# Chunk inverses on four quarters of the array, and a reordered recurrence, in a two-layer hybrid decoder on eight cores

## The chip, the cores and the metric

One Trainium2 chip; the kernel runs on its 8 cores. The metric is the device time of one execution in microseconds, that of the slowest core. Engines are called PE (TensorE), PEld (its weight loads), DVE (VectorE), ACT (ScalarE) and POOL (GpSimd), as in the profile. Every operand here is 32 bits wide. A product of plain float32 operands is two instructions on PE, so a stage written as 16 products shows as 32 loads and 32 matmuls.

## The reference, cut to what matters

Layer 0 has a gated linear attention (GLA) and an RWKV-7 time mixing beside each other, layer 1 a sliding-window attention. The change is in RWKV's and GLA's part of layer 0.

```
def rwkv7_scan(r, decay, k, v, a_vec, b_vec):      # state S (B,H,Nv,Nk)
    def step(S, inp):
        r_t, w_t, k_t, v_t, a_t, b_t = inp
        sa = einsum('bhvk,bhk->bhv', S, a_t)
        S = S * w_t + sa[..., None] * b_t + v_t[..., None] * k_t
        return S, einsum('bhvk,bhk->bhv', S, r_t)
...
    o_b = o_b + jnp.sum(r * k * r_k, axis=-1, keepdims=True) * v
```

GLA: `S_t = diag(exp(g_t)) S_{t-1} + k_t^T v_t; o_t = q_t S_t`, then `o * rsqrt(mean(o*o)) * gla_norm_w`, times `silu(gate)`.

The kernel computes RWKV in 16 chunks (NC) of 64 tokens (C): within a chunk, the step-by-step form is a triangular system, whose 64 x 64 inverse is made for each head and chunk. Only the last 256 tokens (TAIL) are needed behind the recurrence, so outputs are made for the last 4 chunks (TAILS) alone.

## The kernel before, in words

Four pairs of heads (PAIRS) lie in the 128 partitions, the even head of a pair in partitions 0 to 63, the odd one in 64 to 127.

**Diagonal blocks** (`diagonal_blocks`, L485; products at L493). Inside the projections of layer 0, PE makes A B for each chunk and head, 64 x 64, in two halves of 8 chunks, each 64 products (128 instructions), head h from rows h to columns h. DVE copies the 16 x 16 diagonal blocks out (`diagonal_entries`, L779, L784) and inverts them with vector operations into XB.

**Inversion** (`invert_chunks`, L847 to L1089). Sixteen chunks in 8 rounds of two (STREAMS), each chunk with buffers and PSUM banks of its own. A stage makes 8 products for a chunk (`product`, L893, L897): four pairs, two heads, head h from the rows of half h to the columns of half h. In a round PE runs, each for both chunks, u0 (A B times the turned block inverses), half of a_prod of the next round (128 wide: A K and A B), xt1, turn (A turned by the identity), u1, y (128 wide), the other half of a_prod, and w. Only w (L932, L942) sends the rows of each half to the columns of both halves: four quarters of the array. ACT copies AB, XT1, the turned A and Y out of PSUM (L1048, L1059, L1053, L1064), DVE joins M0 and M1 (L986), takes L (L976), sets X0 and its transpose (L962, L969), and the two share W (L1069, L993). In rounds 1 to 3 DVE also makes the suffix of GLA's decays (L998, L1001) and scales GLA's keys (L1007). Each engine's list is written by hand; semaphores count chunks.

**Recurrence** (`run_chunks`, L1092 to L1528). One list of stages for each engine, steps -1 to 16, one RWKV chunk a step; in each step an engine takes the stages that are due, in the order of its tuple. POOL multiplies K and B by the chunk's decay (`decay_kb`, L1192) and at the end multiplies the tail's R by K (L1216). PE makes u (L1224), turns, the state product (L1224), GLA's tiles (L1277, L1279) and their sums (L1287) in the first six steps; from step 6 on GLA's tail: `attend_gla` (L1304, L1309), `products_gla`, `turn_gla_output` (L1343), and R's products (`r_products`, L1354). DVE decays and adds the state (`decay` L1390, `state` L1398), keeps GLA's tile (`keep_gla_tile`, L1403, L1404), norms GLA's output (L1432, L1434), keeps the R products (L1447) and gates (L1441). From step 12 PE also runs the first half of the output projection (`project_gla`, L1366). The turned GLA output lies in the upper half of the attention's bank (BANK_A); so the attention of tile j waits for the gate of tile j-2:

```
            def attend_gla(j):
                after(pe, "gs_set", 1)
                after(pe, "g_att_kept", j)
                after(pe, "g_gated", j - 1)
```

Of the kernel before, what the change touches and what calls it, by code (L numbers as in the profile page):

```python
# [25 lines left out]
P = 128  # L26
# [70 lines left out]
def trunk(nc, x, xres, w0t, wup, gkup, wout0, w1t, wv1, bv1, wout1, par, bout1, fnorm, ident_d, bdones_d,  # L97
          upward_d, scan_d, strict_d, own_d, joint_d, cos_d, sin_d, band_d, out):
    root = ExitStack()
    with root:  # L100
# [39 lines left out]
        with layer0:  # L140
# [37 lines left out]
            with inverting:  # L178
                invert_chunks(nc, sb, sem, inverting, PS, A0, BK, XB, WS, QK[:, 1], GG, small, ident, strict, (joint, own), joint_in,
                              run_tables, run_tables_in)  # L180
# [64 lines left out]
def project0(nc, sem, chain, PS, psum, x, XR, HNH, HNL, WR, WH, WL, RAW, gk_sb, scanm, A0, RT, BK, VT, QK, GV, SG, G, GG, XB, small, ident,  # L245
# [81 lines left out]
    with nc.Block() as block:  # L327
# [46 lines left out]
        def _(pe):  # L374
# [110 lines left out]
            def diagonal_blocks(half):  # L485
# [3 lines left out]
                for c in range(half * NC // 2, (half + 1) * NC // 2):  # L489
                    bank, first = divmod(c * PAIRS * C - half * 4 * HB, HB)  # L490
                    for q in range(PAIRS):
                        for _, rows in halves():
                            last = pe.matmul(psum[rows, 4 + bank, first + q * C:first + (q + 1) * C], A0[rows, q, c * C:(c + 1) * C],  # L493
                                             BK[rows, 1, q, c * C:(c + 1) * C], start=True, stop=True)
# [169 lines left out]
        def _(dve):  # L664
# [114 lines left out]
            def diagonal_entries(half):  # L779

                dve.wait_ge(a_prod, half + 1)
# [65 lines left out]
def invert_chunks(nc, sb, sem, ctx, PS, A0, BK, XB, WS, GK, GG, small, ident, strict, masks, joint_in, next_tables, next_tables_in):  # L847

# [3 lines left out]
    ROUNDS = NC // STREAMS  # L859
    both = range(STREAMS)  # L860
    joint, own = masks

    def buf(name, n=STREAMS):
        return [sb(f"{name}I{u}", [P, PAIRS, C], ctx=ctx) for u in range(n)]

    AB, X0, XT0, XT1, M0, M1 = (buf(n) for n in ("AB", "X0", "XT0", "XT1", "M0", "M1"))
    L, Y = ([sb(f"{n}I{u}", [P, PAIRS, 2, C], ctx=ctx) for u in both] for n in ("L", "Y"))

    names = ("zeroed units_set a_prod ab_kept l_kept x0_set xt0_set u0_prod m0_kept at_prod "
             "at_kept xt1_prod xt1_kept u1_prod m1_kept y_prod y_kept w_prod w_kept w_kept_odd suffix")  # L870
    s = {n: sem("i_" + n) for n in names.split()}

    def flat(b):
        return b[:].rearrange("p q t -> p (q t)")
# [6 lines left out]
    def half_bank(bank):  # L881
        return PS[bank][:, 0:PAIRS * C]

    BANK_U, BANK_Y, BANK_A, BANK_W = ([i, i + 1] for i in range(0, 8, 2))
    with nc.Block() as block:  # L885
# [4 lines left out]

        @block.tensor
        def _(pe):
            def product(bank, lhs, rhs, done, n=C):  # L893

                for q in range(PAIRS):
                    for h, rows in halves():
                        last = pe.matmul(PS[bank][rows, q * n:(q + 1) * n], lhs(q, rows), rhs(q, rows), start=True, stop=True)  # L897
                last.then_inc(s[done], 1)

            def a_prod(c):  # L900

                after(pe, "ab_kept", c - 1)
                after(pe, "l_kept", c - 1)
                product(BANK_A[c % 2], lambda q, rows: A0[rows, q, cols(c)], lambda q, rows: BK[rows, :, q, cols(c)], "a_prod", 2 * C)

            def u0(c):
                after(pe, "xt0_set", c + 1)
                after(pe, "ab_kept", c + 1)
                after(pe, "m1_kept", c - 1)
                product(BANK_U[c % 2], lambda q, rows: AB[c % 2][rows, q], lambda q, rows: XT0[c % 2][rows, q], "u0_prod")  # L910

            def turn_a(c):

                after(pe, "w_kept", c // STREAMS)
                after(pe, "w_kept_odd", c // STREAMS)
                product(BANK_W[c % 2], lambda q, rows: A0[rows, q, cols(c)], lambda q, rows: ident[rows, rows], "at_prod")

            def xt1(c):
                after(pe, "m0_kept", c + 1)
                after(pe, "y_kept", c - 1)  # L920
                product(BANK_Y[c % 2], lambda q, rows: X0[c % 2][rows, q], lambda q, rows: M0[c % 2][rows, q], "xt1_prod")
# [1252 lines left out]
```

## Time and profile before

| what | value |
|---|---|
| median of three runs | 549.16 us (548.24 to 550.02) |
| the profiled execution | 549.17 us |
| its span on the slowest core (core 2) | 547.4 us (all cores 545.0 to 547.4) |
| PE busy in the span | 496.3 us, 91% |
| DVE, ACT, POOL busy | 355.8, 274.0, 116.4 us |
| mean granted clock of the cores | 0.974 to 0.980 |
| where the three parts lie | diagonal blocks 184.8 to 196, inversion 278.9 to 349.8, recurrence 349.8 to 438.8 |

How to read it: the views are those of core 2. A timeline row has the start, the duration of a merged run of like instructions, engine, line, operation, output<-input and count; what stands in brackets is the engine's idle time ahead of it and who ended it. The granted clock is a share of PE's full 2.4 GHz; it has two levels, 1.00 and 0.50, so a number between them is a stretch with both. A matmul's end is modelled, so the distance between the starts of stages tells more of PE's rate than a duration.

### The profile page before, as it was taken

To read this page: it belongs to the slowest core of one execution; us is meant where nothing else is said; L and a number is where in the kernel's file an instruction comes from. 1 tells how busy PE (TensorE), PEld (TensorE's weight loads), DVE (VectorE), ACT (ScalarE), POOL (GpSimd) and SP (SyncE) were. 2 spreads that over 40 slices of the span, in tenths; PEclk is the share of its full clock that TensorE was granted. 3 is DMA by queue.
4 is the path that set the end of the run, shared out by engine and by line. 5 is a ranking of instruction groups with operands and counts; after the bars stand their busy time and mean duration, and the time that the engine had idled before them with its cause. 6 is when DMAs were issued, how large, how long until landed. Compare 5 with 4: busy or idle time off the path is not lost. (4 is left out here: it accounts for less than half of the span.)

```text
span 547.4 us, 12872 instructions; the slowest of 8 cores (545.0 to 547.4 us)
## 1 busy us (share of the span) xinstructions
PE 496.3 (91%) x5392; PEld 411.5 (75%) x5392; DVE 355.8 (65%) x719; ACT 274.0 (50%) x513; POOL 116.4 (21%) x107
## 2 busy tenths in 40 slices
PE   0989987999999999999989999788987998999995
PEld 0889765778787778888879999677774654898883
DVE  1654738694966699999945765467674267484462
ACT  3856946677858254631154445566763342213332
POOL 1401000000002331431300000487432000724501
PEclk9999989899999999999999999999987999999999
DMA  8902121222213421221000000350000079578301
GB/s 221 305 2 61 27 67 38 78 78 51 67 38 78 116 79 38 78 77 49 0 5 5 4 4 5 108 205 1 2 2 1 1 222 317 120 232 262 119 1 38
DMA packets 11433, 43.84 MB, mean 80 GB/s; under 512 B 1936, under 2 KB 3056, under 8 KB 10864
## 3 DMA queue, kind: packets, MB, share of 16 engines
q1 hardware_dynamic: 11376, 43.02, 26.0%
q8 instruction: 43, 0.70, 0.5%
q14 instruction: 14, 0.11, 0.1%
HBM read 42.49 MB, written 0.52 MB: 79 GB/s over the span
## 5 line engine op out<-in xcount | busy, mean ns | idle before, releaser
L238 PE MATMUL ps<-HNH,WH 128*128 128x512 f32 (+2 forms) x208 | 69.9, 355 | 6.5 <-ACT VQ L564 6.5
L238 PE MATMUL ps<-HNL,WH 128*128 128x512 f32 (+2 forms) x208 | 68.5, 348 | 0.0
L229 PE MATMUL ps<-HNH,WH 128*128 128x512 f32 (+2 forms) x176 | 62.5, 355 | 0.0
L229 PE MATMUL ps<-HNH,WL 128*128 128x512 f32 (+2 forms) x176 | 61.3, 348 | 0.0
L229 PE MATMUL ps<-HNL,WH 128*128 128x512 f32 (+2 forms) x176 | 61.2, 348 | 0.0
L1192 POOL TENSOR_TENSOR KBG<-BK,G 64x256 f32<-64x256 f32 x60 | 37.4, 642 | 101.9 <-POOLq L885 82.8
L238 PEld LDWEIGHTS ps<-HNH,WH 128*128 128x128 f32 x208 | 40.9, 196 | 16.5 <-issue 10.9
L238 PEld LDWEIGHTS ps<-HNL,WH 128*128 128x128 f32 x208 | 40.9, 197 | 4.6
L241 PE MATMUL ps<-HNH,WL 128*128 128x512 f32 (+2 forms) x208 | 40.3, 336 | 0.0
L229 PEld LDWEIGHTS ps<-HNH,WH 128*128 128x128 f32 x176 | 33.8, 192 | 5.8 <-issue 2.0
L229 PEld LDWEIGHTS ps<-HNL,WH 128*128 128x128 f32 x176 | 33.8, 192 | 4.2
L229 PEld LDWEIGHTS ps<-HNH,WL 128*128 128x128 f32 x176 | 33.9, 192 | 3.9
L241 PEld LDWEIGHTS ps<-HNH,WL 128*128 128x128 f32 x208 | 32.9, 189 | 4.1
L365 POOL TENSOR_TENSOR WL<-WR,WH 128x1024 fp32r<-128x1024 f32 x8 | 20.3, 2542 | 44.9 <-PE ps L229 39.3
L365 POOL TENSOR_TENSOR WL<-SG,WH 128x1024 fp32r<-128x1024 f32 x1 | 2.4, 2377 | 123.4 <-PE ps L229 123.4
L562 ACT ACTIVATE RAW<-ps,par 128x512 f32<-128x512 f32 (+1 forms) x22 | 14.2, 647 | 25.5 <-PE ps L229 25.5
L1398 DVE TENSOR_TENSOR VSU<-VQ,ps 64x256 f32<-64x256 f32 x30 | 12.5, 418 | 21.6 <-PE ps L1224 21.4
L1479 ACT ACTIVATE VSU<-ps 64x256 f32<-64x256 f32 x32 | 12.1, 379 | 28.5 <-PE ps L1224 28.2
L383 PE MATMUL ps<-ident,BK 128*128 128x128 f32 x64 | 10.8, 317 | 15.7 <-DVE BK L670 15.3
L817 DVE TENSOR_TENSOR VQ<-VQ 128x480 f32<-128x480 f32 (+14 forms) x30 | 23.8, 793 | 1.0
L1783 POOL CAST WO1H<-BK 128x1024 fp32r<-128x1024 f32 x8 | 8.5, 1062 | 72.4 <-POOLq L1551 54.6
L365 POOL TENSOR_TENSOR WL<-RAW,WH 128x1024 fp32r<-128x1024 f32 x6 | 15.2, 2530 | 34.7 <-PE ps L229 25.0
(304 smaller groups left out, 1175.3 us busy)
## 6 DMA issues: line engine op xcount, KB each, us to landing
WR<-in_w0t SPq DMA_DIRECT2D x15, 512.0 KB, 3.6
GV<-in_w1t SPq DMA_DIRECT2D x10, 512.0 KB, 5.4
BK<-in_x SPq DMA_DIRECT2D x8, 512.0 KB, 12.0
A<-in_w0t SPq DMA_DIRECT2D x8, 512.0 KB, 3.7
WO<-in_wout SPq DMA_DIRECT2D x1, 4096.0 KB, 17.5
BK<-in_wout SPq DMA_DIRECT2D x1, 4096.0 KB, 24.0
W1B<-in_w1t SPq DMA_DIRECT2D x8, 512.0 KB, 5.6
RAW<-in_w0t SPq DMA_DIRECT2D x6, 512.0 KB, 3.6
```

The costliest lines, as they stand in the source:

```text
L229: last = pe.matmul(out, a, b, start=(k == 0 and i == 0), stop=(k == n - 1 and i == 2))
L238: pe.matmul(out, ah, b, start=(k == 0 and i == 0), stop=False)
L241: last = pe.matmul(out, lows(k)[0], highs(k)[1], start=False, stop=(k == n - 1))
L365: ins = pool.tensor_tensor(WL[:, n % 2], landing(n), WH[:, n % 3].bitcast(F), ALU.subtract)
L383: last = pe.transpose(PS[4 + g % 4][:, j * P:(j + 1) * P], XR[:, 2 * i + j, k * P:(k + 1) * P], ident[:])
L562: act.activation(RAW[:, n % 2, c0 + 1:c0 + 1 + width], bank[:, 0:width], ACT.Copy, scale=mu)
L817: link(dve.tensor_tensor(step[:, :, :, 0:r], step[:, :, :, 0:r], x[:, :, :, r:r + 1].to_broadcast([P, 2, NC, r]), ALU.mult))
L1192: ins = pool.tensor_tensor(KBG[d % 2][rows, :, at_half, :], BK[rows, i, :, cols(d)], G[rows, :, d:d + 1].to_broadcast([C, PAIRS, C]), ALU. ...
L1398: ins = dve.tensor_tensor(of_parity(VS[(c + 1) % 2][rows], e), SD[rows], by_pair(BANK_S, rows), ALU.add)
L1479: ins = act.activation(of_parity(VU[c % 2][rows], e), by_pair(BANK_U, rows), ACT.Copy)
L1783: pool.tensor_copy(high[:, k, :], raw[:, k, :]).then_inc(wo1_split, 1)
```

## The change

Three things. (1) Inversion: the two chunks of a round share each buffer, copy and semaphore; the copies are twice as wide and half as many. The odd chunk of a round has its heads exchanged between the partition halves in AB, X0, XT0, XT1, M0; a_prod, turn, u1 and y exchange (`crossed`), alternating between the chunks, so that the four quarters are used in turn; u0 and xt1 do not (`straight`). PE's list is shifted: u0 of the next round stands between y and w, xt1, turn and the a_prod of the round after that behind w. AB and L have two buffers, the others one. POOL sets the units of M1. (2) Diagonal blocks: the odd chunks come after the even ones and are exchanged; between the two PE waits for its own last product. (3) Recurrence: DVE's `keep_gla_tile` goes ahead of `decay`; the turned output goes to the bank of the R products, with the waits that this moves; PE's `attend_gla` goes ahead of `r_products`; POOL's R K product waits for the last GLA norm. The number of products on PE is the same.

```
+                chunks = range(half * NC // 2, (half + 1) * NC // 2)
+                for c in (*chunks[0::2], *chunks[1::2]):
+                    if c == chunks[1]:
+                        last.then_inc(a_prod, 1)
+                        pe.wait_ge(a_prod, 2 * half + 1)
...
+                            out = slice((h + c) % 2 * C, ((h + c) % 2 + 1) * C)
...
+            def straight(bank, lhs, rhs, done):
+
+                for u in both:
+                    for q in range(PAIRS):
+                        for _, rows in halves():
+                            last = pe.matmul(psum[rows, bank + u, q * C:(q + 1) * C], lhs(u, q, rows), rhs(u, q, rows), start=True, stop=True)
...
+            def crossed(bank, lhs, rhs, done, n=C, pairs=range(PAIRS)):
+
+                for i, q in enumerate(pairs):
+                    for u in both:
...
+                            out = slice((h + u) % 2 * C, ((h + u) % 2 + 1) * C)
+                            last = pe.matmul(psum[out, bank + u, i * n:(i + 1) * n], lhs(u, q, rows), rhs(u, q, rows), start=True, stop=True)
...
+            def u0(r):
+
+                after(pe, "xt0_set", r + 1)
+                after(pe, "ab_kept", r + 1)
+                after(pe, "y_kept", 2 * r - 1)
+                straight(BANK_Y, lambda u, q, rows: AB[r % 2][rows, u, q], lambda u, q, rows: XT0[rows, u, q], "u0_prod")
...
+                for g, bank in enumerate((BANK_Y, BANK_U)):
+                    crossed(bank, lambda u, q, rows: XT1[rows, u, q], lambda u, q, rows: L[r % 2][rows, u, q], "y_prod", 2 * C,
+                            range(g * PAIRS // 2, (g + 1) * PAIRS // 2))
...
+            a_prod(0)
+            u0(0)
+            xt1(0)
+            turn_a(0)
+            a_prod(1)
             for r in range(ROUNDS):
...
+                u1(r)
+                y(r)
+                if r + 1 < ROUNDS:
+                    u0(r + 1)
+                w(r)
+                if r + 1 < ROUNDS:
+                    xt1(r + 1)
+                    turn_a(r + 1)
+                if r + 2 < ROUNDS:
+                    a_prod(r + 2)
...
+            set_x0(0)
+            keep_l(0)
+            after(dve, "units_m0", 1)
+            join_m0(0)
+            set_x0(1)
+            after(dve, "units_m1", 1)
             for r in range(ROUNDS):
...
+                join_m1(r)
+                if r + 1 < ROUNDS:
+                    keep_l(r + 1)
+                    join_m0(r + 1)
+                keep_w_odd(r)
+                if r + 2 < ROUNDS:
+                    set_x0(r + 2)
                 if r == 1:
                     decay_suffix()
...
+            keep_ab(0)
+            keep_xt1(0)
+            keep_at(0)
             for r in range(ROUNDS):
...
+                if r + 1 < ROUNDS:
+                    keep_ab(r + 1)
+                keep_y(r)
+                keep_w_even(r)
+                if r + 1 < ROUNDS:
+                    keep_xt1(r + 1)
+                    keep_at(r + 1)
...
             pool.wait_ge(s["staged_r"], TAILS)
+            after(pool, "g_norm", TAILS)
             pool.tensor_tensor(RT[:], RT[:], BK[:, 0, :, T0:T], ALU.mult).then_inc(s["rk"], 1)
...
                 after(pe, "g_att_kept", j)
-                after(pe, "g_gated", j - 1)
...
                 after(pe, "g_norm", j + 1)
-                after(pe, "g_att_kept", min(j + 2, TAILS))
+                after(pe, "ar_kept", j + 1)
                 after(pe, "g_gated", j)
                 for q in R2:
-                    last = pe.transpose(PS[BANK_A][:, (GP + q) * P:(GP + q + 1) * P], GO[:, q], ident[:])
+                    last = pe.transpose(PS[BANK_R][:, q * P:(q + 1) * P], GO[:, q], ident[:])
...
                 after(pe, "ar_kept", j)
+                after(pe, "g_gated", j)
                 for h in R8:
...
-                        (products_gla, g - 1, TAILS), (turn_gla_output, g - 2, LAST), (r_products, r if r != 2 else -1, TAILS),
-                        (attend_gla, g, TAILS),
+                        (products_gla, g - 1, TAILS), (turn_gla_output, g - 2, LAST),
+                        (attend_gla, g, TAILS), (r_products, r if r != 2 else -1, TAILS),
...
-                        (norm_gla, LAST if g - 2 == LAST else -1, TAILS), (decay, c + 1, NC - 1),
+                        (norm_gla, LAST if g - 2 == LAST else -1, TAILS),
+                        (keep_gla_tile, c + 1, TILES), (decay, c + 1, NC - 1),
...
-                        (keep_gla_tile, c + 1, TILES), (keep_gla_state, c - TILES + 1, 1),
```

## Rows read from the trace of the kernel before

**Rows 1.** The page: busy time, share and instructions of PE.
```profile
PE 496.3 (91%) x5392; PEld 411.5 (75%) x5392; DVE 355.8 (65%) x719; ACT 274.0 (50%) x513; POOL 116.4 (21%) x107
```
**Rows 2.** Windows (stretch, length, busy of each engine, clock, DMA): inversion, one round.
```profile
278.90:349.80 70.90, 67.05 (x2048) 65.96 (x2049) 42.08 (x104) 35.28 (x81) 0.00 (x0) 1.00 0.02 4
...
290.84:299.00 8.16, 8.16 (x272) 8.16 (x263) 4.83 (x12) 3.99 (x9) 0.00 (x0) 1.00 0.02 5
```
**Rows 3.** Timeline of PE's weight loads in one round of the inversion.
```profile
327.46 1.04 PEld L897 LDWEIGHTS ps<-ident,A 64*64 64x64 f32 x32
328.39 1.05 PEld L897 LDWEIGHTS ps<-XT1I,ABI 64*64 64x64 f32 x32
329.32 1.76 PEld L897 LDWEIGHTS ps<-LI,XT1I 64*64 64x64 f32 x32
331.02 0.93 PEld L897 LDWEIGHTS ps<-BK,A 64*64 64x64 f32 x16
331.82 1.17 PEld L942 LDWEIGHTS ps<-M1I,YI 64*64 64x64 f32 x64
332.88 0.75 PEld L897 LDWEIGHTS ps<-XT0I,ABI 64*64 64x64 f32 x22
```
**Rows 4.** Timeline: products on four row strips.
```profile
109.87 0.71 PE L439 MATMUL ps<-GV,SG 32*128 32x256 f32 x8
```
**Rows 5.** Timeline: the inversion's last y and w.
```profile
345.36 1.76 PEld L897 LDWEIGHTS ps<-LI,XT1I 64*64 64x64 f32 x32
...
346.52 0.60 ACT L1064 ACTIVATE YI<-ps 128x512 f32<-128x512 f32 x1 [1.42 <-PE ps L897]
...
347.40 0.60 ACT L1064 ACTIVATE YI<-ps 128x512 f32<-128x512 f32 x1 [0.28 <-PE ps L897]
348.05 0.56 PEld L942 LDWEIGHTS ps<-M1I,YI 64*64 64x64 f32 x32 [0.32 <-ACT YI L1064]
```
**Rows 6.** Groups by line and form (busy us, mean ns), DVE, 184 to 200 us.
```profile
L784 DVE COPY_PREDICATED RAW<-par,ps 128x512 f32<-128x512 int32 x8 | 5.9, 743 | 5.1 <-PE ps L493 4.9
```
**Rows 7.** Timeline: the suffix of GLA's decays.
```profile
299.41 2.15 DVE L1001 TENSOR_TENSOR small<-small,GG 128x2 f32<-128x2 f32 x11
```
**Rows 8.** Timeline: a half of the diagonal blocks.
```profile
184.75 3.81 PEld L493 LDWEIGHTS ps<-BK,A 64*64 64x64 f32 x128 [0.44 <-issue]
```
**Rows 9.** Timeline: three waits of PE in the recurrence.
```profile
372.75 0.44 PE L1287 MATMUL ps<-VTOK,KTOK 128*64 128x128 f32 x4 [1.07 <-DVE VTOK L1404]
...
393.36 0.45 PE L1304 MATMUL ps<-VQ 64*64 64x64 f32 x8 [0.74 <-DVE SG L1441]
...
400.68 0.45 PE L1304 MATMUL ps<-VQ 64*64 64x64 f32 x8 [1.82 <-DVE SG L1441]
```
**Rows 10.** One line's instructions: duration ns min/median/max, for L1434 and L1390.
```profile
L1434 DVE TENSOR_SCALAR KTOK<-KTOK,small x8: 277/490/2367, 389.9 to 412.0; 128x128 f32<-128x128 f32 x8
...
L1390 DVE TENSOR_TENSOR VQ<-VSU,G x30: 409/422/801, 350.6 to 427.5; 64x256 f32<-64x256 f32 x30
```
**Rows 11.** Timeline: from the last norm to the projection.
```profile
411.84 2.57 DVE L1434 TENSOR_SCALAR KTOK<-KTOK,small 128x128 f32<-128x128 f32 x2
...
411.94 2.39 POOL L1216 TENSOR_TENSOR RT<-RT,BK 128x1024 f32<-128x1024 f32 x1
...
415.21 0.69 DVE L1447 TENSOR_TENSOR WS<-ps,upward 128x512 f32<-128x512 f32 x1
...
416.44 6.39 PE L1366 MATMUL ps<-WO,SG 128*128 128x512 f32 x8 [0.67 <-DVE SG L1441]
```
**Rows 12.** Windows of the recurrence (columns as in rows 2).
```profile
364.00:368.00 4.00, 3.06 (x51) 2.61 (x52) 2.83 (x8) 1.85 (x5) 2.83 (x6) 1.00 0.04 12
...
396.00:400.00 4.00, 2.72 (x48) 2.06 (x44) 2.73 (x7) 2.74 (x9) 2.22 (x4) 1.00 0.00 0
400.00:404.00 4.00, 3.32 (x50) 2.84 (x51) 1.88 (x6) 2.07 (x8) 0.49 (x1) 0.68 0.02 4
...
416.00:420.00 4.00, 3.56 (x5) 1.52 (x6) 1.88 (x5) 0.00 (x0) 0.00 (x0) 0.50 0.01 4
```

More of the change, by code:

```diff
@@ L779, in diagonal_entries @@
             def diagonal_entries(half):
-                dve.wait_ge(a_prod, half + 1)
+                dve.wait_ge(a_prod, 2 * half + 2)
                 a = psum[:, 4:8, :].rearrange("p k n -> p (k n)").rearrange("p (n b s) -> p n b s", b=BLOCKS, s=B)
@@ L889, in _ @@
                 sp.dma_start(dst, src).then_inc(next_tables_in, 16)
+        @block.gpsimd
+        def _(pool):
+            for _, rows in halves():
+                ins = pool.tensor_copy(M1[rows].rearrange("p u q t -> p (u q) t"),
+                                       ident[rows, rows].unsqueeze(1).to_broadcast([C, STREAMS * PAIRS, C]))
+            ins.then_inc(s["units_m1"], 1)
         @block.tensor
         def _(pe):
[L893 to L897, printed above, removed]
-                last.then_inc(s[done], 1)
@@ L900, in a_prod @@
[L900 to L921, printed above, removed]
-            def u1(c):
-                after(pe, "xt1_kept", c + 1)
-                product(BANK_U[c % 2], lambda q, rows: AB[c % 2][rows, q], lambda q, rows: XT1[c % 2][rows, q], "u1_prod")
@@ L946, in _ @@
-            for c in both:
-                a_prod(c)
-            for r in range(ROUNDS):
-                now = [STREAMS * r + u for u in both]
-                coming = [c + STREAMS for c in now if c + STREAMS < NC]
-                for stage, chunks in ((u0, now), (a_prod, coming[:1]), (xt1, now), (turn_a, now), (u1, now), (y, now),
-                                      (a_prod, coming[1:]), (w, now)):
-                    for c in chunks:
-                        stage(c)
+            def straight(bank, lhs, rhs, done):
+                for u in both:
+                    for q in range(PAIRS):
+                        for _, rows in halves():
+                            last = pe.matmul(psum[rows, bank + u, q * C:(q + 1) * C], lhs(u, q, rows), rhs(u, q, rows), start=True, stop=True)
+                last.then_inc(s[done], 1)
@@ new lines, in u0, with xt1 @@
+            def u0(r):
[3 more added lines that the diff above has]
+                straight(BANK_Y, lambda u, q, rows: AB[r % 2][rows, u, q], lambda u, q, rows: XT0[rows, u, q], "u0_prod")
+            def xt1(r):
+                after(pe, "m0_kept", r + 1)
+                after(pe, "y_kept", 2 * r)
+                straight(BANK_U, lambda u, q, rows: X0[rows, u, q], lambda u, q, rows: M0[rows, u, q], "xt1_prod")
@@ new lines, in w @@
+            def w(r):
+                after(pe, "m1_kept", r + 1)
+                after(pe, "y_kept", 2 * r + 2)
+                for u in both:
+                    for q in range(PAIRS):
+                        for i in range(2):
+                            for h, rows in halves():
+                                out = slice((h + i) % 2 * C, ((h + i) % 2 + 1) * C)
+                                last = pe.matmul(psum[out, BANK_W + h, (u * PAIRS + q) * C:(u * PAIRS + q + 1) * C],
+                                                 Y[rows, u, q, 1 - i], M1[rows, u, q], start=True, stop=True)
+                last.then_inc(s["w_prod"], 1)
```

211 lines of the change are left out of this document (91 added, 120 removed).

## The prediction, made before the change was run

> **What bounds the kernel now.** I read the page first: TensorE (PE) is busy for 91% of the span [rows 1], so I look for stretches where the diff shortens PE's work or its waits. Three are touched. In the inversion (70.9 us) PE is busy 67.05 us, VectorE 42.08, ScalarE 35.28; one full round of two chunks takes 8.16 us and PE is busy for all of it [rows 2]. So a round costs what PE's stages cost, and the reader should see which stages run at which rate [rows 3]: 32 loads (with their products) of a straight 64-wide stage take 0.93 us (328.39 less 327.46), 29 ns each; 32 of the straight 128-wide y take 1.70 us, 53 ns each; but the 64 of w, which already sends each half of the rows to both halves of the columns, take 1.06 us, 16.6 ns each. Two quarters of the array are used by the first two, four by w.
>
> **Inversion, a round.** Before: u0, xt1, turn and u1 straight, two halves of a_prod, y, w: 8.2 us. After, the number of products is the same. Straight stay u0 and xt1, 2 x 0.93 = 1.86. Crossed, 64-wide, are turn and u1: 32 x 16.6 ns = 0.53 each, 1.06. Crossed and 128-wide are y and a_prod. No row shows this shape on four quarters: it costs 0.85 if the array's work halves and 1.70 if nothing is gained. I take 0.85, because w is the same instruction at half the width, and because eight 256-wide products, each on one of four strips of 32 rows, end within 0.71 us [rows 4], 0.09 us each, while a 128-wide one on two quarters takes 0.053 at half the width: four share the array there; both ends are kept for the range. With w, 1.06, the sum is 1.86 + 1.06 + 1.70 + 1.06 = 5.68.
>
> Then the waits. A copy now serves both chunks. y is made in two parts; u0 of the next round follows it and needs the first part copied out of its bank. At the end of the inversion [rows 5] half of y is 0.85 us long (345.36 to 346.21), ScalarE starts 0.31 later (346.52), copies for 0.60, and PE goes on 0.05 after a copy (347.40 + 0.60, then 348.05). So u0 starts 0.43 + 0.31 + 0.60 + 0.05 = 1.39 after y's start where y itself ends at 0.85: a wait of 0.54 each round, new. Next, xt1 needs M0, which VectorE joins after u0: 0.27 + 0.74 (a predicated copy 512 wide, [rows 6]) + 0.05 = 1.06, exactly what w takes meanwhile, so it is free, with no slack: any excess is exposed. The copy of XT1 (0.3 + 0.6) lies under turn and a_prod (1.38). Round: 5.68 + 0.54 = **6.2 us**. ScalarE has six copies, 3.6 us; VectorE six of about 0.72, 4.3 us: both fit.
>
> **Inversion, whole.** To the first y: a_prod 0.85, then u0, which waits for VectorE's clear, X0 and its transpose (1.9 in all), 0.93, join 1.06, xt1 0.93, turn 0.53, a_prod 0.85, u1 0.53: 6.7. Seven rounds, 43.4. The suffix of decays (2.15 us of small VectorE operations) now stands ahead of a join with some 1.1 us of slack: 1.0 [rows 7]. The last round has no a_prod: -0.3. From the last y: 0.43 + 0.31 + two copies 1.20 + 0.05, w 1.06, 0.27, copy 0.69: 4.0. Sum 54.8, with the 0.3 of handover 55.1, against 70.9: **-15.8**. GpSimd sets M1 in an interval in which it did nothing; its result is wanted 7 us later, no cost.
>
> **Diagonal blocks.** Each half is 128 loads in 3.81 us [rows 8] and stays so: the even chunks all go straight, then the odd ones all crossed, so four quarters are never in use together. New is PE's wait for its own last product between them, 0.3 us (as behind y, [rows 5]), twice, in a stretch where PE never idles: **+0.6**. Behind that wait stand the odd chunks and the next weight tile. If the chip drained there anyway it would be 0.
>
> **Recurrence.** (a) The tile copy goes ahead of the state's decay. In two steps, eight microseconds apart, PE waits for VTOK, 1.07 us in the second of them (372.75) [rows 9]; after, the copy is done earlier and the decay has slack until the next state: -2.1 for the two. (b) Attention no longer waits for the gate: 0.74 at 393.36 and 1.82 at 400.68 go [rows 9], -2.6. (c) But R's products now wait for the gate (they share its bank): between 0 and 1.2, the turn and the gate of one tile by (e), and I take 0.7, once. (d) The turned output waits for the kept R products. At tile 2 that is state, decay and that copy behind the norm: 0.84 + 0.84 + 0.69 = +2.4 [rows 10, 11], exposed, since the next u stands behind it on PE. (e) The product R K, 2.39 us on GpSimd, starts at 411.94, and VectorE's second scaling of the norm (2.37 us, where 0.28 is the least of the eight) stands still until it ends [rows 10, 11]. The change puts it behind the norm. I hold that this only moves the block: the next on VectorE is the decay, two operations that also read only SBUF and last 0.42 each, up to 0.80 where shorter work of GpSimd meets them [rows 10]; the first passes, the second meets the product. So norm 0.56, decay 0.42, product 2.39, the held operation's rest 0.3, copy 0.69, and by (d) only then the turn, 0.6 with the 0.31 behind it, and the gate, 0.54 (415.21 + 0.69 to 416.44): 5.5 from the norm to the projection instead of 4.6 (411.84 to 416.44): +0.9 [rows 11]. Sum -2.1 - 2.6 + 0.7 + 2.4 + 0.9 = **-0.7**. The granted clock falls where PE has waited (0.68 in 400 to 404 after PE was busy 2.72 of 4 us; 0.50, that is 1.2 GHz, in 416 to 420) [rows 12]; I keep those costs, as waits of the same size remain in both places, and hold 1.7 us either way for one more or less (4 us at 0.68 lose 1.3, 4 us at 0.50 lose 2). The Trainium skill (GPSIMD Engine Reference, Key points) says that GpSimd contends with VectorE's instructions in a two-port mode or with two SBUF inputs. By that rule the decay, which has two, is held as the scaling is; the row of the decay agrees with its 0.80, and without the hold (e) would be -1.5.
>
> **Sum.** 549.17 (the profiled execution: its span 547.4 and 1.8 around it; the median of the three runs is 549.16) - 15.8 + 0.6 - 0.7 = **533.3 us**.
>
> **Rivals.** R1: the crossed 128-wide stages gain nothing. Then y and a_prod cost 1.70 each, the wait behind y vanishes under it, a round is 7.4, eight times +1.16: 542.6. For it: no row has this shape. Against: w and [rows 4]. 8%. R2: the crossed 64-wide stages gain nothing in their new places, bound 0.93 each: +0.4 twice in eight rounds, 539.7. Against it stands w itself, 16.6 ns. 3%. The Trainium skill (TensorE: Matmul & The Clock Gate, "Wait — 56ns, not 53.3ns?") says that matmuls never start closer than about 25 ns; an estimate from it is 0.80 a stage and 537.6 us. Here the row of w disagrees, and the row decides. R3: copies set the round. The joins have no slack; if join and first copy each expose 0.5 us more, a round is 7.2 and the time 541.3. Against: 4.3 of 6.2 us busy. 7%. The Trainium skill (TensorEngine Tiling (Array Packing), PSUM Bottleneck) warns of just this, that the copy out of PSUM may become the bound once TensorE is faster. R4: in the recurrence the new waits (c) and (d) outweigh (a) and (b), with one more fall of the clock: +4, 537.3. 6%. R5, slower: PE's new waits in the inversion bring the clock down to 1.2 GHz. Each round so run adds 5.7 us, so from the third round on the gain is gone (15.9 / 5.7 = 2.8); all eight give 578. For it: the clock did fall after 2.72 of 4 us busy. Against: it held 1.00 at 3.06 of 4 us in 364 to 368 [rows 12], and a new round is busy 5.68 of 6.2. 3%. R6: the edit does not do what it says in (e): the product could start before the decay's first half or after its second; then (e) is -1.5 to +1.5, inside the range.
>
> **How the numbers follow.** My forecast has 73%. A difference of 0.3% is about what a measurement of this kernel can tell. The range takes the forecast's own bounds: below, the diagonal wait 0, (e) without the block -2.4 and a little less of the low clock: 530.0. Above, 1.7 for a fall of the clock in the waits at the inversion's start, 0.1 longer joins (0.8), 1.7 and 1.1 in the recurrence: 538.6, which takes in R4. R1, R3 and most of R2 lie above and are left out with R5. Faster 0.96 (all but R5 and 1% unforeseen), same 0.01, slower 0.03.
>
> **What would show it.** In the new profile: a round of 6.2 us with 0.5 us of PE idle before u0, released by ScalarE's Y; 32 loads of y and of a_prod in 0.85 us; the inversion's clock at 1.00; a short PE gap in the middle of each group of diagonal blocks; no VTOK wait and no gate wait before the attention, but one of over 2 us before the turned output, released by the kept R products; one decay operation of over 2 us beside R K. Wrong would be y's loads at 53 ns (R1), waits for M0I or XT1I above 0.3 us in every round (R3), or a clock under 1.00 there (R5).

## The result, and the profile after

The changed kernel takes 543.05 us (median of 4 runs, 542.98 to 544.34), the kernel before 548.97 beside it (548.24 to 550.02): a ratio of 0.9896, 95% interval 0.9878 to 0.9915. It is faster by 6 us; the forecast was 533.3, in a range of 530.0 to 538.6, a gain of 16. The sign was right, the size was not, and the time lies outside the range. Some executions ran in a slower state of the chip, in which the cores of one die show a lower clock; all times and ratios here leave them out.

The profiled execution took 543.07 us; its slowest core is core 5, span 541.3. The page's line of busy times, which answers to [rows 1]:

```profile
PE 481.6 (89%) x5392; PEld 394.6 (73%) x5392; DVE 350.8 (65%) x678; ACT 267.4 (49%) x483; POOL 117.3 (22%) x109
```

PE has lost 14.7 us of busy time for as many instructions, and its share of the span has fallen: work became shorter and idle time took part of the room. Where, the windows tell (columns as in [rows 2]). First the inversion of core 1 and the ten microseconds in which it starts, then the same of core 5:

```profile
278.40:341.60 63.20, 50.68 (x2048) 46.49 (x2048) 37.79 (x63) 28.94 (x50) 1.21 (x2) 1.00 0.02 5
281.00:291.00 10.00, 8.47 (x344) 7.93 (x344) 6.00 (x9) 3.89 (x7) 0.00 (x0) 1.00 0.01 3
```

```profile
279.20:346.30 67.10, 53.32 (x2048) 49.11 (x2048) 37.81 (x63) 29.05 (x50) 1.22 (x2) 0.95 0.02 5
281.00:291.00 10.00, 7.86 (x199) 7.46 (x201) 4.84 (x8) 2.85 (x6) 0.00 (x0) 0.66 0.01 2
```

Two things are to be seen. The inversion took 70.9 us before, and PE was busy for 67 of them [rows 2]; now it takes 63.2 where the clock holds, and PE is idle for 12.5 of them. The forecast had 55.1. And on core 5 the granted clock is 0.66 in these ten microseconds, a stretch with both of its levels, 1.2 and 2.4 GHz. Six of eight cores show this fall, cores 1 and 6 do not. Inversions by core: 66.1, 63.3, 66.1, 66.0, 66.7, 67.1, 64.6, 67.2; mean 65.9.

The idle time has an odd place. PE's weight loads in a round of core 1 (the timeline, which answers to [rows 3]):

```profile
294.30 0.77 PEld L920 LDWEIGHTS ps<-XT0I,AB0I 64*64 64x64 f32 x22 [0.57 <-issue]
295.59 0.36 PEld L920 LDWEIGHTS ps<-XT0I,AB0I 64*64 64x64 f32 x9 [0.52 <-issue]
...
295.87 1.07 PEld L981 LDWEIGHTS ps<-M1I,YI 64*64 64x64 f32 x63
296.99 1.01 PEld L920 LDWEIGHTS ps<-M0I,X0I 64*64 64x64 f32 x32
297.86 0.48 PEld L929 LDWEIGHTS ps<-ident,A 64*64 64x64 f32 x21
299.54 0.25 PEld L929 LDWEIGHTS ps<-ident,A 64*64 64x64 f32 x10 [1.20 <-issue]
...
302.51 0.65 PEld L920 LDWEIGHTS ps<-XT0I,AB1I 64*64 64x64 f32 x19 [0.55 <-issue]
```

The 0.57 ahead of u0 (L920, XT0I) is the wait for ScalarE's Y that the forecast priced at 0.54. The others are new: 0.52 after 22 loads of that u0, 1.20 after 21 loads of the turned stage. No wait stands in the middle of a stage; nothing there depends on anything that its first product did not. From round to round the cut in the turned stage comes after 24, 21, 18, 15, 12, 9 and 6 loads: three loads and three products earlier each time. The cuts in u0, in the four rounds that have one, fit the same step: after 22, 19, 13 and 7. A round has 512 loads and products and some six other instructions, so a cut comes every 256 instructions. From one u0 to the next 8.21 us go by here, 7.37 in the mean of this core's last six rounds, and 7.37 to 7.60 in the means of the eight cores.

In the diagonal blocks (core 2; answers to [rows 8]) a half is now two groups with a wait between:

```profile
182.03 1.94 PEld L498 LDWEIGHTS ps<-BK,A 64*64 64x64 f32 x64 [0.44 <-issue]
184.18 1.94 PEld L498 LDWEIGHTS ps<-BK,A 64*64 64x64 f32 x64 [0.20 <-PE ps L498]
```

4.09 us for 3.81, 0.28 a half, as forecast. The recurrence takes 84.5 to 86.9 us, mean 85.5, for 88.6 to 89.1. Core 2 from the third norm on, to be held against [rows 11]:

```profile
396.17 0.41 PE L1381 MATMUL ps<-ident,KTOK 128*128 128x128 f32 x2 [2.21 <-issue]
...
400.79 0.17 DVE L1471 RECIPROCAL small<-small 128x2 f32<-128x2 f32 x1 [0.96 <-ACT small L1556]
400.99 0.48 DVE L1473 TENSOR_SCALAR KTOK<-KTOK,small 128x128 f32<-128x128 f32 x2
401.39 2.89 DVE L1429 TENSOR_TENSOR VQ<-VSU,G 64x256 f32<-64x256 f32 x2
401.64 2.36 POOL L1255 TENSOR_TENSOR RT<-RT,BK 128x1024 f32<-128x1024 f32 x1 [0.82 <-DVE KTOK L1473]
...
405.11 0.41 PE L1381 MATMUL ps<-ident,KTOK 128*128 128x128 f32 x2 [3.75 <-issue]
...
406.43 2.08 PE L1405 MATMUL ps<-WO,SG 128*128 128x512 f32 x2
```

PE waits 2.21 us before the turned output, and the decay stands still beside GpSimd's R K product, 2.89 us for two; from the norm's scaling to the projection 5.44 us go by (400.99 to 406.43), where the kernel before took 4.60. The forecast had 2.4 and 5.5.

### The profile page after: what moved, and what is told of

Same layout as the page of the kernel before. It is cut to its first block and busy times, and to the rows that moved or that the text cites. A ratio compares the mean times of both kernels' runs of the same rounds, so it can differ in the third digit from the quotient of the medians.

```text
span 541.3 us, 12713 instructions; the slowest of 8 cores (535.3 to 541.3 us)
## 1 busy us (share of the span) xinstructions
PE 481.6 (89%) x5392; PEld 394.6 (73%) x5392; DVE 350.8 (65%) x678; ACT 267.4 (49%) x483; POOL 117.3 (22%) x109
## 5 line engine op out<-in xcount | busy, mean ns | idle before, releaser
L1230 POOL TENSOR_TENSOR KBG<-BK,G 64x256 f32<-64x256 f32 x60 | 37.1, 638 | 85.2 <-POOLq L900 65.9
L1437 DVE TENSOR_TENSOR VSU<-VQ,ps 64x256 f32<-64x256 f32 x30 | 12.5, 418 | 18.1 <-PE ps L1263 17.9
```

The source lines that it names most:

```text
L1230: ins = pool.tensor_tensor(KBG[d % 2][rows, :, at_half, :], BK[rows, i, :, cols(d)], G[rows, :, d:d + 1].to_broadcast([C, PAIRS, C]), ALU. ...
L1437: ins = dve.tensor_tensor(of_parity(VS[(c + 1) % 2][rows], e), SD[rows], by_pair(BANK_S, rows), ALU.add)
```

## The experiments

The theory formed from the round above, called S below: TensorE gets its instructions no faster than 256 in some 3.7 us, so a round of 518 instructions can't fall below 7.5 us whatever its products cost. Its rivals are A, by which a round is the sum of its stages and the lost time lies somewhere fixed, and C, by which the copies of ScalarE and VectorE set the round. Ratios are to the kernel before, run beside each; the changed kernel's is 0.9896.

**Crossing taken back.** Every crossed stage writes straight, in the inversion (shown) and in the diagonal blocks; order, copies and waits stay those of the change.

```diff
-                            out = slice((h + u) % 2 * C, ((h + u) % 2 + 1) * C)
+                            out = rows
```

> The changed kernel with the exchange alone undone: a_prod, turn, u1 and y go straight, on two quarters, copies and order stay; so does the wait inside the diagonal blocks. Theory S (TensorE's instructions arrive at a limited pace, about 3.7 us for each block of 256, so that a round of some 518 cannot be shorter than 7.5 us): the stages now need 4 x 0.93 + 2 x 1.70 + 1.06 = 8.2 us a round, more than delivery, so a round is 8.2, the gaps in the middle of stages vanish or stay under 0.3 us, and the time is 543.0 + 8 x 0.75 + 1.5 = 550 us. Theory C (the copies set the changed round): 8 x 0 to 0.3, 543 to 546 us.

Measured: 554.96 us, 1.0118 (1.0090 to 1.0146); inversion 76.8 to 78.7 us. So crossing is worth 12 us, more than the change as a whole. Without it the new inversion is 6 to 8 us longer than the old one: its rounds take 9.3 us, where the kernel before had 8.16. One round of core 5:

```profile
307.58 1.04 PEld L920 LDWEIGHTS ps<-XT0I,AB1I 64*64 64x64 f32 x32
308.49 1.06 PEld L981 LDWEIGHTS ps<-M1I,YI 64*64 64x64 f32 x64
309.59 1.01 PEld L920 LDWEIGHTS ps<-M0I,X0I 64*64 64x64 f32 x32
310.52 0.66 PEld L929 LDWEIGHTS ps<-ident,A 64*64 64x64 f32 x18
312.03 0.48 PEld L929 LDWEIGHTS ps<-ident,A 64*64 64x64 f32 x13 [0.85 <-issue]
```

Even here there is one stall a round, behind w, whose 128 instructions take 1.1 us, and xt1. The 256 instructions ahead of the stall (36 of the turned stage, 64 of xt1, 128 of w, 28 of u0, so from 308.1 to 311.2) took 3.1 us, and 3.9 with it. The slower half of the round shows none. Of the two expected times the 550 of S is the nearer, and 5 us short: the limit acts on each 256 instructions and not on the round's mean, so one fast stretch is enough for a stall. The most direct cut of the instruction count, three of the four pairs of the turned stage left out, has no measured time.

**Satisfied waits.** 32 waits of TensorE, all long fulfilled, behind w in every round, in the changed kernel and in the one before.

```diff
                 w(r)
+                for _ in range(32):
+                    after(pe, "a_prod", 1)
```

> The changed kernel with 32 more instructions in TensorE's list in each of 8 rounds, waits that are long satisfied, which give the array nothing to do. Theory S: each costs its delivery, 32 x 14.4 ns = 0.46 us a round, 3.7 us in all, 546.7 us. Theories P and C: nothing, or the same small price that the kernel before pays for the same waits.

> The kernel before with the same 32 satisfied waits in each round. Theory S: its round of 8.16 us leaves room for 8.16 / 3.7 x 256 = 565 instructions, and 518 + 32 are 550, so nothing or at most 0.3 us a round where the list has just been short: 549 to 551 us. If instead the waits cost their own time on TensorE, it is the same 3 to 4 us as in the changed kernel.

Measured: 552.73 us (1.0062, 1.0037 to 1.0086) and 561.16 (1.0221, 1.0194 to 1.0248), 9.7 us above the changed kernel and some 12 above the kernel before. Both numbers missed, as a fulfilled wait costs much more than its place in a stream of instructions. Core 2 of the changed kernel's run, then core 2 of the other:

```profile
309.40 1.04 PEld L920 LDWEIGHTS ps<-M0I,X0I 64*64 64x64 f32 x32 [1.53 <-issue]
310.31 0.60 PEld L929 LDWEIGHTS ps<-ident,A 64*64 64x64 f32 x32
```

```profile
301.31 1.04 PEld L897 LDWEIGHTS ps<-XT0I,ABI 64*64 64x64 f32 x32 [1.53 <-issue]
```

1.53 us for 32, 48 ns each, in both. In the changed kernel the turned stage behind it runs through its 32 loads: most of the stalls are gone, since the waits gave the instructions time to come. That the waits cost the changed kernel less agrees with S, but the test was too coarse to decide: the clock also fell within its inversion (0.94 to 0.97 in the mean behind the first 12 us), which it did on only three cores of the other.

**Half the columns.** From the second round on y and a_prod multiply 64 columns in place of 128. This leaves out half of two results, so the output isn't the reference's; the number of instructions stays.

```diff
-                            last = pe.matmul(psum[out, bank + u, i * n:(i + 1) * n], lhs(u, q, rows), rhs(u, q, rows), start=True, stop=True)
+                            last = pe.matmul(psum[out, bank + u, i * n + o:i * n + o + (w or n)], lhs(u, q, rows), rhs(u, q, rows), start=True, stop=True)
```

> The changed kernel (543.05 us), in which, from the second round on, the 128-column stages of the inversion multiply 64 columns only: the A products leave out their first factor (L keeps the first round's), the y products their second (half of Y is stale), so the output isn't the reference's. The number of TensorE's instructions is the same; a 32-load stage falls from 0.89 us towards the 0.53 us of the turned and u1 stages, 0.36 us each, twice a round over 7 rounds, 5.0 us of array time. Theory S (a round lasts as long as the delivery of its 518 instructions, some 3.75 us for each 256): nothing comes back, 543 us (541.5 to 544.5). Rival A (the round is the sum of its stages with a fixed loss somewhere): 538 us (537 to 539). Rival C (the copies of ScalarE and VectorE set the round): 543 too, which w_wide tells apart.

Measured: 543.19 us (0.9901, 0.9879 to 0.9924): nothing came back in the time. Core 3, at full clock, its inversion and a part of a round:

```profile
277.90:340.10 62.20, 45.85 (x2049) 42.24 (x2049) 37.68 (x63) 28.27 (x51) 1.23 (x3) 1.00 0.02 5
```

```profile
306.62 0.59 PEld L929 LDWEIGHTS ps<-L1I,XT1I 64*64 64x64 f32 x32
307.88 0.57 PEld L920 LDWEIGHTS ps<-XT0I,AB0I 64*64 64x64 f32 x16 [0.67 <-issue]
308.88 0.54 PEld L920 LDWEIGHTS ps<-XT0I,AB0I 64*64 64x64 f32 x16 [0.43 <-issue]
```

y's loads take 0.59 us where they took 0.90; PE is busy 4.8 us less than on core 1 above, and the inversion is 1.0 us shorter. Rival A falls; S and C stand. The round of this core is 7.16 us in the mean, 3.5 us for each 256 instructions, so the 3.7 of S is a typical figure and no firm floor.

**w with both factors at once.** Half as many products, with 128 columns of weights.

```diff
-                        for i in range(2):
-                            for h, rows in halves():
...
+                        for h, rows in halves():
+                            last = pe.matmul(psum[:, BANK_W + h, (u * PAIRS + q) * C:(u * PAIRS + q + 1) * C],
+                                             Y[rows, u, q].rearrange("p k t -> p (k t)"), M1[rows, u, q], start=True, stop=True)
```

> The changed kernel with the 32 products of w made as 16, each with both factors of Y as 128 columns of weights (y writes them in the right order), the output the same. A round has 64 instructions less, 454 for 518; the array time of w is the same or more (1.07 us). Theory S: a round falls from some 7.5 us to 454/256 x 3.75 = 6.65 us (the forecast's sum of stages and one wait, 6.2, lies under it), 0.85 x 7 = 6 us, 537 us (536 to 538.5). Rivals A and C: 543 us, as no stage and no copy is shorter.

Measured: 544.56 us (0.9912, 0.9884 to 0.9941), not 537. A round of core 0, the whole of it:

```profile
288.32 1.04 PEld L920 LDWEIGHTS ps<-XT0I,AB1I 64*64 64x64 f32 x32 [0.60 <-issue]
289.43 1.86 PEld L980 LDWEIGHTS ps<-M1I,YI 64*128 64x128 f32 x32
291.36 1.01 PEld L920 LDWEIGHTS ps<-M0I,X0I 64*64 64x64 f32 x32
292.24 0.60 PEld L929 LDWEIGHTS ps<-ident,A 64*64 64x64 f32 x32
292.71 0.90 PEld L929 LDWEIGHTS ps<-BK,A 64*64 64x64 f32 x32
293.52 0.66 PEld L929 LDWEIGHTS ps<-XT1I,AB1I 64*64 64x64 f32 x32
294.05 0.90 PEld L929 LDWEIGHTS ps<-L1I,XT1I 64*64 64x64 f32 x32
295.55 1.04 PEld L920 LDWEIGHTS ps<-XT0I,AB0I 64*64 64x64 f32 x32 [0.60 <-issue]
```

Not one stage is cut, in any round: with 454 instructions in 7.23 us the limit of S, 6.65, isn't reached. The time was lost elsewhere. First, w took 1.93 us (291.36 less 289.43) where it took 1.12, 58 ns for each load instead of 17. Second, the inversion did get shorter, 64.6 us in the mean of the cores for 65.9, but the recurrence behind it ran at a lower clock (0.90 to 0.93 in its first 50 us) and took 86.1 to 88.5 us for 84.5 to 86.9. So the expectation missed by its pricing of the wide product and by the clock behind it, and the same row tells what a round without stalls would cost with the narrow one: 7.23 - 0.81 = 6.4 us, the forecast's 6.2 within 0.2. C falls too: the copies are the same, and the one wait a round is 0.60 (a second, 0.41 for M1, stands in the one round that has the suffix of decays).

**Every second pair wide.** The same edit for odd pairs alone.

> The changed kernel with w as 128-column weights for every second pair only: 24 products for 32, 32 instructions less a round, at some 0.4 us more of array time (the wide ones take 58 ns for a load, the others 17). Theory S (a round is the longer of its stages, here 6.44 + 0.4 = 6.85 us, and of the delivery of its 486 instructions at 3.7 to 3.75 us for 256, 7.1 us): 7.1 for 7.5 us a round, 2.5 us less in seven rounds, 540.5 us (539.5 to 542 with the clock's scatter). Rival (the stalls in the middle of stages have another cause than the number of instructions, and the wide products add their time): 545 to 546 us.

Measured: 546.15 us (0.9946, 0.9926 to 0.9966), a miss in the number again. In the timeline w takes 2.61 us, more than all wide or all narrow (wide and narrow products alternate, and don't overlap well), the round 7.71, and no stage is cut. The rival named the time and S the picture; the price of the mixed w, put at 0.4 us and found at 1.5, was wrong.

**The delivery alone.** 16 turned stages of no use, on banks not yet in use, ahead of the inversion.

```diff
+            for _ in range(16):
+                for q in range(PAIRS):
+                    for u in both:
+                        for h, rows in halves():
...
+                            pe.matmul(psum[out, BANK_W + u, q * C:(q + 1) * C], A0[rows, q, chunk_cols(0, u)], ident[rows, rows],
+                                      start=True, stop=True)
             a_prod(0)
```

> The changed kernel with 16 turned stages of A (64x64 by 64 columns, on four quarters) of no use ahead of the inversion's first product: 1024 instructions of TensorE, waited for by none and writing what nobody reads; the output is the same. A turned stage without a stall took 0.53 us, 16.5 ns for a load and a product. Rival A (a fast stage costs what its array time is, and the stalls come from elsewhere): 8.5 us more, 551.5 us, with no stall in them. Theory S (256 instructions take some 3.7 us to be delivered, whatever they do): stalls in the middle of these stages at every 128 loads, 13 to 15 us more in all, 556.5 to 558 us, stalls ended some 1.4 us after each packet of the instruction queue.

Measured: 552.49 us (1.0057, 1.0038 to 1.0076). Core 3, the loads of these stages, and its inversion:

```profile
278.72 3.80 PEld L990 LDWEIGHTS ps<-ident,A 64*64 64x64 f32 x251 [0.90 <-issue]
283.90 1.95 PEld L990 LDWEIGHTS ps<-ident,A 64*64 64x64 f32 x128 [1.38 <-issue]
287.91 1.95 PEld L990 LDWEIGHTS ps<-ident,A 64*64 64x64 f32 x128 [2.05 <-issue]
291.91 0.14 PEld L990 LDWEIGHTS ps<-ident,A 64*64 64x64 f32 x3 [2.05 <-issue]
```

```profile
278.70:356.90 78.20, 59.10 (x2560) 54.49 (x2561) 37.95 (x63) 28.97 (x51) 1.22 (x2) 1.00 0.02 5
```

This is S with nothing around it. 251 loads and their products run through at 15 ns a pair, as some were already there; from then on exactly 128 loads and 128 products run in 1.95 us and PE stands for 2.05, waiting for nothing: 4.00 us for each 256. The packets of the instruction queue on this core (from the trace's DMA records, start and end in us of the span) fit in between:

```
281.30-282.44   285.65-286.57   289.55-290.45
```

Each stall ends 1.3 to 1.5 us behind the end of a packet, and each packet starts 1.6 to 1.8 us after the block before it was begun: one block is fetched while one runs. The page counts 43 such packets of 16 KB (0.70 MB) before and after the change, and 47 in this run: four more, for 1024 more instructions. The inversion with these stages is 15.0 us longer than core 1's above, for the array's 8.5. In the mean of the cores it is 11.5 longer and the run's time rose by 9.4 only, as the clock stayed at 1.00 at the start on all cores and the useless work covered the first waits; the expectation of the time left that out. By the time alone rival A, with 551.5, would have been the nearer; but it had no stalls, and the rows have them.

**The clock at the inversion's start.** Two ways: GpSimd's units later, so that VectorE's first copy has less beside it; and useless wide products in PE's two first waits. Theory K is that these two waits make the clock fall, and that the fall costs what the six cores lose.

```diff
         def _(pool):
+            after(pool, "xt0_set", 1)
```

```diff
             a_prod(0)
+            fill(4)
             u0(0)
+            fill(2)
             xt1(0)
```

> The changed kernel, in which GpSimd copies M1's units only once XT0 of the first round is there, instead of beside VectorE's first copy. That copy took 1.10 us where it stands alone at 0.6 to 0.7, and TensorE waited 1.76 us for XT0 before its first u0, after which the clock was granted at half on six of eight cores. Theory K (that contention is what makes the first wait long and the clock fall): the wait falls to 1.2 us or so and the clock stays, 539.5 to 541 us. Rival: the clock falls all the same, 542.5 us.

Measured: 542.66 us (0.9891, 0.9855 to 0.9926), no difference to be told from the change's own. The clock still fell on four cores of eight; the inversions had a mean of 64.4 us, 1.5 less than the change's, but the slowest took 67.1 as before.

> The changed kernel with products of no use (128x128 by 512 columns) in the two first waits of the inversion, 4 ahead of the first u0 (TensorE waited 1.76 us there) and 2 ahead of the first xt1 (1.08 us); the output is the same. Theory K (these two waits are what makes the clock fall to half at the start of the inversion, on six of eight cores of the changed kernel, which costs such a core 2.5 to 3 us: inversion 66.1 for 63.3 us): the granted clock stays 1.00 on all cores, the inversion takes 63 to 64.6 us everywhere, 540.5 us in all. Rival (the clock falls for another reason, or the useless products delay the real ones by what the clock gives): half clock on some cores still, 542.5 to 543.5 us.

Measured: 545.07 us (0.9927, 0.9905 to 0.9950). The windows of the first microseconds, core 4:

```profile
281.00:291.00 10.00, 9.62 (x211) 6.38 (x211) 4.52 (x7) 2.69 (x5) 0.00 (x0) 1.00 0.01 2
```

The clock is 1.00 there on every core, so those waits are what makes it fall; but the six products took longer than the waits, and the inversion 66.4 to 69.2 us. With one product in each wait, two in all (the expectation counts three, but the kernel has `fill(1)` twice):

> The changed kernel with 2 products of no use ahead of the first u0 and 1 ahead of the first xt1, in place of 4 and 2: in the run with 4 and 2 the clock stayed 1.00 on all eight cores, but they took 3.6 and 1.8 us where the waits were 1.76 and 1.08, and the inversion 66.4 us and more. At 0.86 us each these three fit into the waits. Theory K: clock 1.00 at the start of the inversion on all cores, inversion 63.3 to 65 us, 540.5 us (539.5 to 541.5). Rival (what is left of the idle time still lets the clock fall on some cores): 542 to 543.5 us.

Measured: 541.97 us (0.9865, 0.9836 to 0.9893), the interval overlapping with that of the change. Core 2, at 1.00 throughout:

```profile
278.80:345.60 66.80, 53.01 (x2052) 47.29 (x2053) 37.80 (x63) 28.98 (x51) 1.22 (x2) 1.00 0.02 4
```

The clock was kept everywhere, and the inversion's mean fell from 65.9 to 65.3 us only. Theory K is right on the cause and wrong on the worth: what the faster start gives, later stalls mostly take. With full clock on all cores the inversions still spread from 63.9 to 66.8 us, and they follow the distance between the packets of instructions: 3.73 us in the mean on the core with 63.9, 3.99 on that with 66.8. As a packet is only fetched once the block before is begun, this alone doesn't tell cause from effect, and why a core gets its blocks at one or the other pace, no run here tells.

**The recurrence of before** behind the new inversion.

> The new inversion and diagonal blocks with the recurrence of the kernel before. Theory Q (the recurrence's edits are worth 3 to 4 us, not the 0.7 of the forecast): 546 us (545.3 to 547.5), recurrence 88.7 to 89.1 us. Rival P (they are worth 0.7 us; the rest came with the clock, which the new inversion leaves higher): 543.7 us, recurrence 85 to 87 us.

Measured: 545.84 us (0.9936, 0.9919 to 0.9954). By the time Q is right: the edits bring 2 to 3 us. By the parts neither is. The mean recurrence of the cores is 88.9 us before, 86.9 with the new inversion alone, and 85.5 with the edits too: 2.0 us of the 3.4 came with what stands ahead of it, 1.4 with the edits. Its recurrences here last 83.7 to 90.1 us; the windows of core 7 and of core 1:

```profile
343.20:393.20 50.00, 41.30 (x710) 34.39 (x710) 36.36 (x81) 33.42 (x74) 35.28 (x57) 1.00 0.24 86
393.20:427.90 34.70, 30.45 (x446) 20.99 (x444) 16.96 (x37) 15.72 (x39) 7.42 (x9) 0.95 0.01 2
```

```profile
343.00:393.00 50.00, 43.20 (x692) 35.98 (x692) 34.43 (x75) 33.35 (x74) 34.40 (x57) 0.93 0.25 86
393.00:433.00 40.00, 34.07 (x460) 23.21 (x460) 19.14 (x43) 15.69 (x39) 7.46 (x9) 0.87 0.01 2
```

The same code takes 84.7 us with a clock of 1.00 and 0.95, and 90.0 with 0.93 and 0.87. The changed recurrence at 1.00 and 0.95 takes 84.5 (core 2):

```profile
342.90:392.90 50.00, 43.94 (x784) 37.13 (x786) 37.87 (x84) 35.93 (x83) 36.91 (x60) 1.00 0.25 87
392.90:427.40 34.50, 27.46 (x372) 18.19 (x369) 15.99 (x34) 12.93 (x31) 5.47 (x7) 0.95 0.01 1
```

So at this clock the edits are worth 0.2 us; at 0.93 and 0.91 they are worth 0.9 (87.1 on core 6 of this run, 86.2 on core 1 of the changed kernel). The rest is the clock: no core of the changed kernel is under 0.91 in the second part, where four are at 0.87 in this run and all eight were in the kernel before.

**R K at its place of before, and later still.**

```diff
-            after(pool, "g_norm", TAILS)
```

```diff
-            after(pool, "g_norm", TAILS)
+            after(pool, "decayed", NC - 2)
```

> The changed kernel without the wait that puts GpSimd's R K product behind the norms (its place is that of the kernel before). The forecast put this move at +0.9 us. Waiting longer still (the last but one decay) gave 3.0 us. Theory (what costs is GpSimd's 2.4 us lying on VectorE's last decays, and the early place avoids that too): 540.5 to 542.2 us. Rival (the early place holds up the copies or norms ahead and is no better): 543 to 544 us.

> The changed kernel, in which GpSimd's R K product waits for the last but one decay of the state instead of the norms, so that it no longer holds VectorE's last decay up (2.9 us for two, of which one took 2.47 beside GpSimd's 2.36 us). Theory (this block of VectorE is on the path to the output projection): 1.5 to 2 us less, 541.3 us. Rival (the path goes over GpSimd, whose product now comes later and is waited for instead): 543 to 544 us.

Measured: 542.48 us (0.9882, 0.9866 to 0.9899) at the old place, and 540.05 (0.9840, 0.9820 to 0.9859) behind the decay. The late one, core 3:

```profile
404.16 0.17 DVE L1471 RECIPROCAL small<-small 128x2 f32<-128x2 f32 x1 [0.96 <-ACT small L1556]
404.36 0.48 DVE L1473 TENSOR_SCALAR KTOK<-KTOK,small 128x128 f32<-128x128 f32 x2
404.76 0.84 DVE L1429 TENSOR_TENSOR VQ<-VSU,G 64x256 f32<-64x256 f32 x2
405.63 0.69 DVE L1486 TENSOR_TENSOR WS<-ps,upward 128x512 f32<-128x512 f32 x1
...
407.50 0.67 PE L1405 MATMUL ps<-WO,SG 128*128 128x512 f32 x1
```

The decay takes 0.84 us for 2.89, and scaling to projection 3.14 us (404.36 to 407.50) for 5.44. The change's move of R K shifted the block from the norm to the decay, and gained nothing that can be told from noise; a place behind both gains 3 us, 2.3 of them between these two rows.

**Both together.** The late R K with the two useless products, and the same with late units. (Both kernels have `fill(1)` twice; the expectations speak of 2 and 1 in the first and of 1 and 1 in the second.)

> The changed kernel with the late R K product of GpSimd (3.0 us gained alone) and the 2 and 1 products of no use in the inversion's first waits. If both act on their own: 540.05 less 2 to 2.5, 537.8 us (537 to 539). If the clock merely falls elsewhere later: 540 us.

> As the one before, but with M1's units late on GpSimd (the first wait 0.4 us shorter) and 1 and 1 products of no use. 0.4 us less than it if the clock holds, 537.4 us; 540 us if the idle time that is left makes the clock fall.

Measured: 537.55 us (0.9785, 0.9758 to 0.9811) and 538.63 (0.9805, 0.9784 to 0.9825), not to be told apart. Both beat both kernels, by 10 to 11 and by 4 to 6 us; the late R K gives most of it.

## Why the prediction missed

**The inversion, -15.8: the mis-sized step.** "Round: 5.68 + 0.54 = 6.2 us" was the sum of PE's stages and one wait. Its terms hold: the wait is 0.57 to 0.60; a 128-wide crossed stage 0.82 to 0.87 from start to start (0.85 taken, which settles R1), a 64-wide one 0.47 to 0.52 (R2 falls); the joins fit beside w. A round without stalls is 6.4 us. What the step left out is that a round is also 518 instructions, which have to be delivered. The kernel before was near the limit unseen, 8.16 us for 518, 4.0 for each 256; the forecast asked for 256 in 3.1. It came out at 7.37 us a round on core 1, at full clock. Of the 8.2 us by which that core's 63.3 exceeds the forecast's 55.1, 7.0 are the eleven stalls in the middle of stages; 0.7 lies ahead of the first y, as the first u0 began 2.66 us behind a_prod for 1.9. The rest is the 0.2 a round, less what the suffix of decays did not cost: it was put at 1.0, and where the stalls are absent, with w wide, PE waits 0.41 for it.

**The clock at its start.** The forecast put 1.7 us for a fall into its upper end and not into the sum. It fell on six cores, and these need 66.0 to 67.2 where the two others took 63.3 and 64.6. R5, the clock at 1.2 GHz through the rounds, did not come: 1.00 from 12 us after the inversion's start on, on all cores.

**Diagonal blocks, +0.6:** 0.28 a half, right.

**The recurrence, -0.7:** its waits went and came where they were told: (a) the changed copy of VTOK no longer holds PE up, (b) nor does the gate hold the attention, (c) the R products wait for the gate, 1.2 us in one place where 0.7 was taken, (d) 2.21 us for 2.4, (e) 5.44 for 5.5, and its price without the hold, -1.5, is what the late R K shows (3.14 for 4.60). At an equal clock they sum to -0.2 to -0.9. The mean over the cores is -3.4, the difference being the clock, which the forecast had kept as it was: so the near hit of the steps hides a term, 2.5 to 3.2 us of gain, that it put at nothing. It worked against the miss in the inversion. The Trainium skill (GPSIMD Engine Reference, Key points), by whose rule the decay with its two SBUF inputs is held while GpSimd works, is borne out: 2.89 us for the two beside R K's 2.36, 0.84 without it. R4 did not come.

**The slowest core.** The cores' mean span fell by 8.5 us (546.4 to 537.8), the slowest one's by 6.1. Before, all cores had nearly the same clock and lay within 2.4 us; after, its falls differ from core to core, they lie 6.0 apart, and the time is that of the last. The forecast summed one core's stages and had no term for this.

The three rivals with times near the result, R1 (542.6), R3 (541.3) and R2 (539.7), named other causes, and the profile shows none of them: no 53 ns loads, no wait for M0I or XT1I in every round. Being near in time they would have been taken for right without the trace. The Trainium skill states the mechanism (Runtime: NRT & Kernel Launch, Instruction fetch mechanics): instructions come to an engine in blocks of 16 KiB, 256 of them, the next being fetched while the current one runs. Blocks of that size are what the queue's packets and the cuts at every 256 show. The same section calls the cost of crossing into a new block mostly hidden; here it is 2.05 us for each block where the instructions are at their shortest, and the measurement decides.

## What to carry to other kernels

Where small products are made faster, count instructions beside array time: for each 256 of an engine (loads and products both) compare their own time, stretch by stretch, with the 3.6 to 4.0 us that their delivery took here, and take the longer. A cut in the middle of a stage that moves by a fixed number of instructions each round is its mark. And when a long operation of GpSimd is moved, look at what VectorE does at the new place: a move from one short VectorE operation on the path to another gains nothing.

## What the runs showed that I had not expected

- A fulfilled wait of TensorE's costs 48 ns (32 in 1.53 us).
- A product with 64 rows by 128 columns of weights and 64 moving columns takes 58 ns for each load, where the two 64x64 ones on four quarters that it replaces take 2 x 17; alternated with narrow ones, w as a whole took 2.61 us for 1.12 narrow and 1.93 wide.
- Instructions at 15 ns a pair ran for 251 pairs before the first stall, then stalled for 2.05 us of every 4.00.
- Keeping the clock up at the inversion's start gained 0.6 us of the 2.6 by which the cores with and without the fall differed; later stalls mostly took back the rest.
